# The blocks of the modulation: four before the first norm, the other eight of each layer in that layer's recurrence

## What was changed

The prologue now also loads the four blocks of rows 0 and 1 of layer 0 (8.4 MB, in four loads of two k-rows), ahead of x, ctx and the constants, and sums them there; the modulation stage is gone. Each layer's recurrence sums the other eight blocks of its own layer, and layer 0's also the first four of layer 1. So layer 0's recurrence has 48 units as before, and layer 1's has 32 where it had none; the number of units placed after group s of the scores is as before, up to the new total.

```diff
--- before.py
+++ after.py
@@ -202,11 +202,11 @@
         h_dram = nc.dram_tensor("h_rows", (TOK, D), F32).ap()
         y_dram = nc.dram_tensor("expert_sums", (2 * (TOK + P), D), F32).ap()
         g["rows_sems"] = [nc.alloc_semaphore(name=n) for n in ("gathered0", "gathered1", "gathered2", "scattered")]
+        g["mods"] = mods[0]
         prologue(nc, A, g)
-        g["mods"] = mods[0]
-        modulation(nc, A, g, 0)
+        g["mods_of"] = mods
         for layer in range(DEPTH):
-            g["mods"], g["mods_next"] = mods[layer], (mods[layer + 1] if layer + 1 < DEPTH else None)
+            g["mods"] = mods[layer]
             with ExitStack() as mix:
                 g["pt"] = sb(f"p_tok{layer}", [P, NT, 1536], stack=mix)
...
@@ -232,14 +232,22 @@
 
 def prologue(nc, A, g):
 
-    x, cst, cT, lb = g["x"], g["cst"], g["cT"], g["lb"]
+    x, cst, cT, lb, mods = g["x"], g["cst"], g["cT"], g["lb"], g["mods"]
+    PART, FIRST = 2, 4
...
-        with stage(nc, "prologue", "loaded streams acted own ready") as (block, loaded, streams, acted, own, ready):
+        w = es.enter_context(nc.sbuf_tensor("w_mod_t", [P, KT, FIRST * BANK], F32))
+        b = es.enter_context(nc.sbuf_tensor("b_mod_t", [1, FIRST * BANK], F32))
+        one = es.enter_context(nc.sbuf_tensor("one_row", [1, 2], F32))
+        ps = es.enter_context(nc.psum_tensor("mod_ps", [P, BANK], F32))
+        with stage(nc, "prologue", "loaded streams acted own ready w0 w1 w2 w3 bias ones c_ready summed kept") as (
+                block, loaded, streams, acted, own, ready, w0, w1, w2, w3, bias, ones, c_ready, summed, kept):
+            w_in = (w0, w1, w2, w3)
...
-                sp.dma_start(cst[:, :], A["consts"]).then_inc(streams, 16)
+                sp.dma_start(b[:, :], A["b_mod"][0:1, 0:FIRST * BANK]).then_inc(bias, 16)
+                for n in range(KT // PART):
+                    sp.dma_start(w[:, n * PART:(n + 1) * PART, :], A["w_mod"][0:1, n * PART * P:(n + 1) * PART * P, 0:FIRST * BANK]
+                                 .rearrange("a (k p) n -> p (a k) n", p=P)).then_inc(w_in[n], 16)
                 sp.dma_start(x[:, 0:NTX, :], A["x"][0].rearrange("(t p) d -> p t d", p=P)).then_inc(streams, 16)
                 sp.dma_start(x[:, NTX:NT, :], A["ctx"][0].rearrange("(t p) d -> p t d", p=P)).then_inc(streams, 16)
+                sp.dma_start(cst[:, :], A["consts"]).then_inc(streams, 16)
...
+            @block.tensor
+            def _(pe):
+                pe.wait_ge(c_ready, 1)
+                for k in range(KT):
+                    if k % PART == 0:
+
+                        pe.wait_ge(w_in[k // PART], 16)
+                    for c in range(FIRST):
+                        nc.tensor.matmul(ps[32 * c:32 * c + 2, :], cT[:, k, :], w[:, k, c * BANK:(c + 1) * BANK], start=(k == 0), stop=False)
+                pe.wait_ge(bias, 16)
+                pe.wait_ge(ones, 1)
+                for c in range(FIRST):
+                    last = nc.tensor.matmul(ps[32 * c:32 * c + 2, :], one[0:1, :], b[0:1, c * BANK:(c + 1) * BANK], start=False, stop=True)
+                last.then_inc(summed, 1)
 
             @block.vector
...
-                o(nc.vector.tensor_tensor(cT[:, :, :], craw[:, :, :], csig[:, :, :], ALU.mult))
+                nc.vector.tensor_tensor(cT[:, :, :], craw[:, :, :], csig[:, :, :], ALU.mult).then_inc(c_ready, 1)
...
-                dve.wait_ge(streams, 48)
...
-def modulation(nc, A, g, layer):
-
-    cT, cst, mods = g["cT"], g["cst"], g["mods"]
-    NBUF, CH = 3, 12
-    with ExitStack() as es:
-        w = es.enter_context(nc.sbuf_tensor("w_mod_t", [P, NBUF, 6 * D], F32))
-        b = es.enter_context(nc.sbuf_tensor("b_mod_t", [1, 6 * D], F32))
-        one = es.enter_context(nc.sbuf_tensor("one_row", [1, 2], F32))
-        ps = es.enter_context(nc.psum_tensor("mod_ps", [P, 3, BANK], F32))
-        with stage(nc, "mod", "w0 w1 w2 bias w_used ones summed kept") as (block, w0, w1, w2, bias, w_used, ones, summed, kept):
-            w_in = (w0, w1, w2)
-
...
-                for k in range(KT):
-                    if k >= NBUF:
-
-                        sp.wait_ge(w_used, k - NBUF + 1)
-                    sp.dma_start(w[:, k % NBUF, :],
-                                 A["w_mod"][layer:layer + 1, k * P:(k + 1) * P, :].rearrange("a p n -> (a p) n")
-                                 ).then_inc(w_in[k % NBUF], 16)
-
...
                 dve.wait_ge(summed, 1)
...
+                for c in range(FIRST):
+                    nc.vector.tensor_copy(mods[32 * c:32 * c + 2, 0, :], ps[32 * c:32 * c + 2, :]).then_inc(kept, 1)
...
-    nxt = layer + 1 if layer + 1 < DEPTH else None
+
+    BATCHES = [(layer, 1), (layer, 2)] + ([(layer + 1, 0)] if layer + 1 < DEPTH else [])
...
-    CHUNKS = 6 * D // BANK
     WIDE = 4
+    CHUNKS = WIDE * len(BATCHES)
     UNITS = CHUNKS // WIDE * 2 * KT
 
     def units_by(s):
-        return min(UNITS, 4 + 10 * (s + 1) // 7) if s >= -1 and nxt is not None else 0
+        return min(UNITS, 4 + 10 * (s + 1) // 7) if s >= -1 else 0
...
-                if nxt is not None:
-                    sp.dma_start(b_mod[:, :], A["b_mod"][nxt].rearrange("(c n) -> c n", n=BANK)).then_inc(bias_in, 16)
-                    for u in range(UNITS):
-                        quad, k = u // KT, u % KT
-                        if u >= 3:
-
-                            sp.wait_ge(mod_used, u - 2)
-                        sp.dma_start(w_mod[:, u % 3, :, :], A["w_mod"][nxt, k * P:(k + 1) * P, quad // 2 * WIDE * BANK:(quad // 2 + 1) * WIDE * BANK]
-                                     .rearrange("p (c n) -> p c n", n=BANK)[:, :, quad % 2 * MC:(quad % 2 + 1) * MC]).then_inc(mod_in[u % 3], 16)
+                sp.dma_start(b_mod[0:2 * WIDE, :], A["b_mod"][layer].rearrange("(c n) -> c n", n=BANK)[WIDE:3 * WIDE, :]).then_inc(bias_in, 16)
+                if CHUNKS > 2 * WIDE:
+                    sp.dma_start(b_mod[2 * WIDE:3 * WIDE, :], A["b_mod"][layer + 1].rearrange("(c n) -> c n", n=BANK)[0:WIDE, :]).then_inc(bias_in, 16)
+                for u in range(UNITS):
+                    quad, k = u // KT, u % KT
+                    of, part = BATCHES[quad // 2]
+                    if u >= 3:
+
+                        sp.wait_ge(mod_used, u - 2)
+                    sp.dma_start(w_mod[:, u % 3, :, :], A["w_mod"][of, k * P:(k + 1) * P, part * WIDE * BANK:(part + 1) * WIDE * BANK]
...
+                        of, part = BATCHES[b]
 
                         act.wait_ge(mod_done, 2 * b + 2)
                         for c in range(WIDE):
                             rows = slice(32 * c, 32 * c + 2)
-                            nc.scalar.activation(g["mods_next"][rows, b, :], ps_o[rows, b % 2, :], ACT.Copy).then_inc(mod_kept, 1)
+                            nc.scalar.activation(g["mods_of"][of][rows, part, :], ps_o[rows, b % 2, :], ACT.Copy).then_inc(mod_kept, 1)
...
-                if nxt is not None:
-                    pool.wait_ge(mod_used, UNITS)
+
+                pool.wait_ge(mod_used, UNITS)
...
-                            pe.wait_ge(bias_in, 16)
+                            pe.wait_ge(bias_in, 16 * (CHUNKS // (2 * WIDE) + CHUNKS % (2 * WIDE) // WIDE))
```

More of the change, by code:

```diff
@@ L274, in _ @@
                 o = Own(dve, own)
+                nc.vector.memset(one[:, :], 1.0).then_inc(ones, 1)
                 dve.wait_ge(loaded, 96)
@@ L297, in _ @@
                 nc.vector.tensor_tensor(lb[:, :, 1, :], lb[:, :, 1, :], lg[:, :, :], ALU.add).then_inc(ready, 1)
-def modulation(nc, A, g, layer):
-    cT, cst, mods = g["cT"], g["cst"], g["mods"]
-    NBUF, CH = 3, 12
-    with ExitStack() as es:
-        w = es.enter_context(nc.sbuf_tensor("w_mod_t", [P, NBUF, 6 * D], F32))
-        b = es.enter_context(nc.sbuf_tensor("b_mod_t", [1, 6 * D], F32))
-        one = es.enter_context(nc.sbuf_tensor("one_row", [1, 2], F32))
-        ps = es.enter_context(nc.psum_tensor("mod_ps", [P, 3, BANK], F32))
-        with stage(nc, "mod", "w0 w1 w2 bias w_used ones summed kept") as (block, w0, w1, w2, bias, w_used, ones, summed, kept):
-            w_in = (w0, w1, w2)
-            @block.sync
-            def _(sp):
-                sp.dma_start(b[:, :], A["b_mod"][layer:layer + 1, :]).then_inc(bias, 16)
-                for k in range(KT):
-                    if k >= NBUF:
-                        sp.wait_ge(w_used, k - NBUF + 1)
-                    sp.dma_start(w[:, k % NBUF, :],
-                                 A["w_mod"][layer:layer + 1, k * P:(k + 1) * P, :].rearrange("a p n -> (a p) n")
-                                 ).then_inc(w_in[k % NBUF], 16)
-            @block.vector
-            def _(dve):
-                nc.vector.memset(one[:, :], 1.0).then_inc(ones, 1)
-                dve.wait_ge(summed, 1)
[L328 to L345, removed]
@@ L1062, in _ @@
                 sp.dma_start(onorm[:, :], A["hgrn_onorm_g"][layer:layer + 1, :].broadcast_to([P, HEAD])).then_inc(loaded, 16)
-                if nxt is not None:
```

(19 more changed lines are left out.)

## The program it belongs to

```python
mx = (jax.nn.silu(c) @ w_mod + b_mod).reshape(b, 6, d).transpose(1, 0, 2)[:, :, None, :]
mc = (jax.nn.silu(c_ctx) @ w_mod + b_mod).reshape(6, 1, 1, d)

hx = modulate(rms_norm(x, norm1_g), mx[0], mx[1])
hc = modulate(rms_norm(cx, norm1_g), mc[0], mc[1])
... # projections; global attention, convolution, window attention, recurrence on hx @ w_in and hc @ w_in
x = x + mx[2] * (jnp.concatenate([y_glob, y_conv, y_win, y_rec], axis=-1) @ w_out)
tokens = modulate(rms_norm(x, norm2_g), mx[3], mx[4]).reshape(b * n, d)
if with_ctx:
    ...
    cx = cx + mc[2] * (jnp.concatenate([yc_glob, yc_conv, yc_win, yc_rec], axis=-1) @ w_out)
    hc2 = modulate(rms_norm(cx, norm2_g), mc[3], mc[4]).reshape(b * l, d)
    tokens = jnp.concatenate([tokens, hc2], axis=0)

f = moe_ffn(tokens, router_w, router_bias, ...)
x = x + mx[5] * f[:b * n].reshape(b, n, d)
```

## Where the time went without the edit

| | |
|---|---|
| median of 3 runs | 3287.76 us (3283.19 to 3288.63) |
| profiled execution, its own time | 3290.41 us |
| span of its profile | 3288.6 us |
| mean granted clock | 0.89 |
| PE busy | 2721.3 us, 83% |
| DVE busy | 1193.2 us, 36% |
| ACT busy | 729.9 us, 22% |
| POOL busy | 561.8 us, 17% |
| HBM read | 569.89 MB |

### Its profile

One profiled execution on the slowest core, in us unless ns is written; L12 is line 12 of the kernel. 1 busy time (PEld: TensorE's weight loads), 2 busy tenths in 40 slices (PEclk: granted clock), 3 DMA queues, 4 the chain that ended last, 5 costly groups with the idle time before them and its releaser, 6 DMA issues. The chain is left out here.

```text
span 3288.6 us, 32280 instructions
## 1 busy us (share of the span) xinstructions
PE 2721.3 (83%) x10916; PEld 1491.7 (45%) x10917; DVE 1193.2 (36%) x2575; ACT 729.9 (22%) x1195; POOL 561.8 (17%) x348
## 2 busy tenths in 40 slices
PE   3799996759787999999999399994588778889884
PEld 0368653444453444444444258654434333334332
DVE  0375545951352222222221556547634211111112
ACT  0214354220101222222222114342210111121110
POOL 0002200610001222222222003204200211221120
PEclk8799897878688999999999699896687889999997
DMA  8211001621415879999998312000014699999995
GB/s 364 47 52 52 1 1 49 194 69 51 171 59 187 303 236 318 374 366 368 361 341 270 115 53 64 1 1 4 33 50 183 219 356 369 376 369 367 366 355 182
DMA packets 193303, 632.83 MB, mean 192 GB/s; under 512 B 40045, under 2 KB 87661, under 8 KB 158713
## 3 DMA queue, kind: packets, MB, share of 16 engines
q1 hardware_dynamic: 160314, 529.56, 41.9%
q0 software_dynamic: 32832, 101.22, 13.0%
HBM read 569.89 MB, written 79.17 MB: 197 GB/s over the span
## 5 line engine op out<-in xcount | busy, mean ns | idle before, releaser
L2078 DVE TENSOR_TENSOR ex_sig<-ex_sig,ex_ps_g 128x256 f32<-128x256 f32 x111 | 46.7, 421 | 1076.1 <-ACT ex_sig L2110 1076.1
L2178 PE MATMUL ex_ps_g<-moe_w_gu,ex_rowsT 128*128 128x512 f32 x704 | 314.1, 599 | 5.7 <-DMA moe_w_gu<-in_exp_w_up 3.2
L1946 POOL DMA_INDIRECT ex_rows<-h_rows,ex_at_in x113 | 154.9, 1371 | 861.8 <-DVE ex_at_in L2035 821.5
L2178 PE MATMUL ex_ps_g<-ex_w_gu,ex_rowsT 128*128 128x512 f32 x592 | 260.3, 592 | 0.0
L556 PE MATMUL p_ps<-w_in_t,hT 128*128 128x256 f32 x1056 | 230.8, 380 | 3.7 <-PE p_ps L556 3.1
L1957 POOL DMA_INDIRECT expert_sums<-ex_res,ex_at_out x111 | 175.7, 1582 | 300.4 <-ACT ex_res L2104 162.9
L2173 PE MATMUL ex_ps_g<-moe_w_gu,ex_rowsT 128*64 128x512 f32 x496 | 173.2, 667 | 58.2 <-DMA ex_w_gu<-in_exp_w_up 35.9
L2110 ACT ACTIVATE ex_sig<-ex_ps_g 128x256 f32<-128x256 f32 x111 | 42.7, 385 | 787.0 <-PE ex_ps_g L2178 477.3
L556 PEld LDWEIGHTS p_ps<-w_in_t,hT 128*128 128x128 f32 x1056 | 199.6, 190 | 35.2 <-issue 8.6
L2178 PEld LDWEIGHTS ex_ps_g<-moe_w_gu,ex_rowsT 128*128 128x128 f32 x704 | 131.9, 192 | 157.1 <-issue 153.2
L2173 PE MATMUL ex_ps_g<-ex_w_gu,ex_rowsT 128*64 128x512 f32 x464 | 166.9, 675 | 39.8 <-DMA ex_w_gu<-in_exp_w_up 23.3
(11 more groups left out here) (369 smaller groups left out, 3818.6 us busy)
## 6 DMA issues: line engine op xcount, KB each, us to landing
moe_w_gu<-in_exp_w_gate SPq DMA_DIRECT2D x64, 1024.0 KB, 12.3
moe_w_gu<-in_exp_w_up SPq DMA_DIRECT2D x64, 1024.0 KB, 18.1
moe_w_down<-in_exp_w_down SPq DMA_DIRECT2D x64, 1024.0 KB, 14.1
ex_w_gu<-in_exp_w_gate SPq DMA_DIRECT2D x64, 1024.0 KB, 12.3
ex_w_gu<-in_exp_w_up SPq DMA_DIRECT2D x64, 1024.0 KB, 16.1
ex_w_down<-in_exp_w_down SPq DMA_DIRECT2D x64, 1024.0 KB, 15.0
w_mod_t<-in_w_mod SPq DMA_DIRECT2D x8, 3072.0 KB, 17.9
rec_w_mod<-in_w_mod SPq DMA_DIRECT2D x48, 512.0 KB, 4.6
```

The costliest lines, as they stand in the source:

```text
L1946: pool.indirect_dma_start(out=rows[:, b % 2, :], out_offset=None, in_=h_dram[:, :], in_offset=bass.IndirectOffsetOnAxis(ap=at_in[:, b, :], ...
L2178: last = nc.tensor.matmul(ps_g[:, 0:2 * HID], rowsT[:, k * P:(k + 1) * P], w[:, :, k, :], start=(k == 0), stop=(k == KT - 1))
```

## Forecast, written ahead of the run

The prediction took waiting for loads to bound the kernel up to the first norm, and loads to be nearer the limit in layer 1's levels. Sum: 3287.8 - 58 + 8 = 3238 us, range 3228 to 3249.

## Timing with the edit

Run time went down by 1.6%.

| | before | after |
|---|---|---|
| median | 3285.48 us (3280.94 to 3288.63, 4 runs) | 3238.24 us (3232.70 to 3242.01, 4 runs) |
| ratio | | 0.9839, 95% interval 0.9822 to 0.9856 |
| span of the profile | 3288.6 us | 3240.2 us |
| mean granted clock | 0.89 | 0.892 |
| PE busy | 2721.3 us | 2719.7 us |

The account below looks back on a forecast made before the run.

Parts of the forecast that it names:

- The front, 58 us: Start to first norm: one stage loads 13.1 MB at 405 GB/s, norm starts near 39.5 us, 58 us removed.
- Layer 0's recurrence, no change: Layer 0's recurrence: keeps its 48 units, only of other blocks, so no change in time.
- Layer 1's recurrence, 8 us given back: Layer 1's recurrence: 32 new units, loads nearer the limit, cost 8 us; between nothing and 18 allowed.
- 0.67 us a unit: Layer 1's recurrence: one unit, a sixth of a k-row's matmuls, takes TensorE 0.67 us, 21 us in all.
- 0.8 us in each of ten levels: Layer 1's first ten of 14 levels: each counted 0.8 us longer, late units holding back scores, 8 us together.
- 5.0 us of loads against a level of 5.35: Layer 1's levels: 2.9 units at 1.8 us with three buffers need 5.0 us of loads; a level takes 5.35.
- The way to the other side: Layer 1's recurrence: no overlap, 32 units each hold TensorE 4.6 us, 147 us, ending about 3377 us; slower 0.02.

## Review

### Why the prediction was right

What was forecast: 3238 us, from 58 us less at the front and 8 us more in layer 1's recurrence. Measured: 3238.24 us, 47.2 us less by the medians (ratio 0.9839, 0.9822 to 0.9856, which is 47 to 58 us less). The main cause is that the first norm no longer waits for the loads of eight blocks: it starts at 39.47 us instead of 97.45, 58.0 us earlier, and everything follows it.

- **The front, 58 us: right, in size and in place.** The forecast was 13.1 MB at the measured 405 GB/s, landed at about 38 us and the norm at 39.5. The last load landed at 38.5 us, 33.9 us after the first weight load was issued (32.3 by the rate alone), and the norm started at 39.47. The sums and copies ended at 34.46, under the load of x, as said. Two runs split it. With four blocks summed in a stage of their own behind the prologue, the norm started at 51.57 us and the kernel took 41.0 us less than before; with all twelve blocks in one stage with x, it started at 82.30 us and the kernel took 14.7 us less. So fewer bytes ahead of the norm are 43 to 46 us, and one stage instead of two 12 to 15 us. The second part comes from the weights no longer being issued behind a stage of their own for x, where the first of them takes another 8.0 us from its issue to the first matmul, and from the last sums and copies, which in one stage run under the load of x.
- **Layer 0's recurrence, no change: right.** Its 48 units are as many as before, and the stretch took 168.2 us against 168.5.
- **Layer 1's recurrence, 8 us given back: right in kind, too large, and wrong in shape.** Its levels took 77.5 us against 72.3, so 5.2 us. The forecast work was right, 0.67 us a unit: the 28 units between the first and the last score took 19.2 us, with 2.9 us of sums with the bias that the forecast left out. The prediction spread the cost evenly, 0.8 us in each of ten levels, and laid it to the loads. Nothing in it gives the 0.8: its own working, 5.0 us of loads against a level of 5.35, gives no loss, and it took two levels of 5.35 us for all, where four of the 13 intervals between levels were only 4.3 to 4.4 us long and the scores took 3.75 us of one of them. The kernel before with these units alone had levels of 79.3 us; with the units but only three of their 32 loads, 75.5 us. So about 3 us are TensorE's own work and about 4 us, in that pair, the loads. One profile of each stands behind these shares, and single intervals vary by about 1 us without units. Both fall in few of the 13 intervals: TensorE's work where two units and the bias sums stand ahead of a group of scores while the clock is low (8.3 us instead of 4.4), the loads where the direction changes and VectorE waits for all scores (11.3 us with the loads, 8.0 without). In most others the gap that TensorE had while VectorE worked took the units up. That a unit ahead in the program holds the scores behind it is what the Trainium skill says in "TensorE: Matmul & The Clock Gate", section "Step-by-step: what each phase is for": matmuls stay in program order; the trace agrees, with scores 2.8 us behind the sums ahead of them.
- **The clock, left out of the sum.** The granted clock in the levels rose from 0.67 to 0.82, and the scores took 38.3 us instead of 44.2. How much of that came from the units, and whether it shortened the levels, is not shown: the kernel with all twelve blocks in one stage has no units in layer 1, had a clock of 0.74 and 40.2 us of scores there, and its levels took 71.7 us, 0.6 less than before.
- **What the sum did not have.** 58.0 less 5.2 is 52.8 us. The ratio of 0.9839 agrees (53 us), while the medians differ by 47.2, the lower end of its interval of 47 to 58 us. In the profiled pair the stages of the experts, which the change does not touch, took 3.7 and 3.2 us longer. Over the six kernels profiled they took 982.2 to 987.9 us in layer 0 and 814.0 to 823.9 us in layer 1, with the same code in them and one execution of each kernel profiled, so these 7 us need no cause in the change. That the forecast is met to the microsecond is therefore partly luck: a loss overestimated by 3 us stood in for this, and so did the kernel before, taken at 3287.8 us, which a fourth run brought to 3285.48.
- **The way to the other side** was that each of the 32 units holds TensorE for a whole landing, 147 us. That did not happen: between the first and the last score of layer 1 TensorE waited 12.8 us for these loads ahead of weight loads and 8.7 us ahead of matmuls, in part the same waits. VectorE's waits for the scores rose only from 5.8 to 8.6 us, so most of these waits did not reach it. First after, then before:

```profile
PEld rec_ps_o L1272 <- DMA rec_w_mod<-in_w_mod: 12.8, 13, 1.9
...
PE rec_ps_s L1307 <- DVE p_feat L1206: 10.5, 5, 2.9
PE rec_ps_o L1272 <- DMA rec_w_mod<-in_w_mod: 8.7, 12, 1.5
DVE p_feat L1206 <- PE rec_ps_s L1307: 4.8, 6, 2.2
DVE rec_qe L1041 <- PE rec_ps_s L1307: 3.8, 1, 3.8
```

```profile
PE rec_ps_s L1321 <- DVE p_feat L1220: 27.3, 10, 5.2
...
DVE rec_qe L1057 <- PE rec_ps_s L1321: 3.3, 1, 3.3
...
DVE p_feat L1220 <- PE rec_ps_s L1321: 2.5, 4, 1.0
```

(Waits in that stretch: us in total, times, longest us. TensorE's wait for VectorE ahead of the scores fell from 27.3 to 10.5 us: the units filled some 17 us of it.)

### What to carry to other kernels

At the start of a kernel, where there is little to hide a load under, list what the first dependent stage needs and load that alone; here a third of a 25 MB weight matrix was needed, and the rest cost 5 us in a stage whose loads were idle instead of about 43 at the front. Put loads that need no sums last in the same stage, so that sums and copies run under them. Work fitted into gaps is not charged per unit: look for the few places where several pieces, or a late load, meet a short gap ahead of something that others wait for.

### What the runs showed of the hardware that was not expected

- A load's rate did not suffer from shorter rows: 3.1 MB with rows of 24 KB landed every 7.3 us in the kernel with twelve blocks (66.58 less 59.24), 429 GB/s, and 2.1 MB with rows of 8 KB every 4.98 us, 421 GB/s.
- The same 224 records of the scores of layer 1 took 44.2 us in the kernel before, at a mean clock of 0.67, and 40.2 us at 0.74 in another kernel with the same recurrence and no units. With units between them they took 37.7 to 40.4 us at 0.80 to 0.86, in four kernels. So the clock of unchanged work differed from one profile to the next, and with the units it was higher in each.
- The experts of layer 1, the same code in all, took 814.0 to 823.9 us in the profiles of six kernels, a spread of 10 us, twice the effect of the units.
